# Decoder block on one core: the token mixer computed in one pass, or in two with a carried state

## The chip, the cores and the metric

The kernel runs on one core of one Trainium2 chip. The metric is the device time of one execution in microseconds (us). Five engines work side by side, each through its own instructions in order: TensorE (PE in the rows, PEld for its weight loads), VectorE (DVE), ScalarE (ACT), GpSimd (POOL) and SyncE (SP), which only issues DMAs here. They wait for one another through semaphores.

## The reference, cut to what matters

```python
h = concat([meta(16 rows), x(512 rows)])               # 528 x 1024, float32
z = rmsnorm(h) @ w_in                                  # 1024 x 6144
a, b, q, k, v, g, gate_c, gate_r = split(z)            # 512 512 512 512 1024 1024 1024 1024
c = a * sigmoid(b)                                     # causal depthwise convolution, 31 taps,
conv_out = silu(layernorm(conv31(c))) @ conv_proj      # over the tokens, 512 channels
# retention, 4 heads (dk 128, dv 256): q and k rotated by position; the weight of key j for
# query i is gamma_h ** (i - j) for j <= i. It can be carried as a state (dk x dv) per head.
ret_out = (rms(retention(q, k, v)) * silu(g)) @ ret_proj
h = h + (sigmoid(gate_c) * conv_out + sigmoid(gate_r) * ret_out) @ w_out
xn = rmsnorm(h)
# PEER, per token and head (8): 2 x 128 key scores, top 16 of each side, top 16 of the 256 sums
#   -> 16 of 16384 experts; softmax over them
# act = gelu(u_tab[expert] . xn);  out = sum over 8 x 16 of gate * act * v_tab[expert]
y = rmsnorm(h + out)[16:]
```

Each token reads 128 rows of `u_tab` and 128 rows of `v_tab`, 4 KB each.

## The kernel before, in words

The 512 tokens are four tiles of 128 (`NT`), and the 16 meta tokens come before them. The kernel has two stages.

**The mixer.** PE computes `z` piece by piece from twelve chunks of `w_in` (1024 x 512 each, 2 MB; list `weight_chunks`). A product of `w_in` is made of three products of halves: each weight is split into a high and a low part, ACT writes the high part (`high_part`, L825) and POOL the low part (L1378), half a chunk at a time (24 pieces), and PE multiplies high by high, low by high and high by low (`products`). `channels_first` makes b, a, q and k with channels on partitions, in two cuts of 264 tokens; `project` makes v, g, the gates gr and gc with tokens on partitions, one unit for each tile and each 512 columns. DVE rotates q and k (L1063 to L1065), runs the convolution as 31 multiply-adds for each of four channel groups (`convolve`, L1074), applies the decay to the scores (L1111) and scales the outputs (L1124). All of this is done for all 528 tokens at once. Then for tile 0 alone the projections rp (`ret_proj`), cp (`conv_proj`) and wo (`w_out`), the norm, and its queries and key scores (wq0, s0) follow.

**The gathers.** A group is one tile and one head: 32 groups (`GROUPS`), tile by tile. For each, DVE finds the experts (`route`), POOL issues 16 indirect DMAs for rows of u (L1403) and 16 for rows of v (L1409, one group behind), 128 rows each, into two rings of eight slots; DVE forms the 16 dot products (`dot`, L1303) and the weights (`weigh`, whose L1323 I take as the end of a group), and PE adds the weighted rows in four quarters (`add_rows`, L739). A group is routed two groups ahead.

**Work beside the gathers.** The function `background()` lists what the mixer still owes: rp, cp, the gate gr and wo of tiles 1 to 3 and their queries and scores (wq, s), each with a weight. From the weights it computes a place, that is a quarter of a group, at which PE, ACT and DVE each put the step into their own order: the first 30 of weight (`AHEAD`) at place -1, the rest spread so that the scores' first head is reached at quarter 22 (`HEADS_FROM`). Here plain float32 products are used; each shows as two PE instructions. The chunks come through two slots (`WSLOTS`) and one extra, each loaded by SP when the last unit that used its slot is done (`last_of`). PE's order in group 0 is: the remaining wq0 and s0, `turn_experts(0)`, place -1, then the quarters. DVE takes its part of place -1 after the dot products from k = 6 of group 0 on (`dve_beside_ahead`), the rest between dot products 2, 5, 10 and 13.

Eight PSUM banks are handed out in turn by `plan_banks`.

Of the kernel before, what the change touches and what calls it, by code (L numbers as in the profile page):

```python
# [26 lines left out]
NT = T // P  # L27
KD = D // P
# [7 lines left out]
HALF = L // 2  # L36
PH = 8
# [9 lines left out]
HEADS_FROM = 22  # L47
# [13 lines left out]
REST = range(1, NT)  # L61


def first_units():


    units = [("xT", 0, 0, "act")] + [("xT", t, i, "dve") for t in range(1, NT + 1) for i in range(2)]
    units += [("b", c, i, "act") for c in range(CT) for i in range(2)]
    units += [("a", c, i, "dve") for c in range(CT) for i in range(2)]
    units += [("q", h, 0, "dve") for h in range(HEADS)]  # L70
    units += [("k", h, i, "dve") for h in range(HEADS) for i in range(2)]
    units += [("v", n, t, "act") for n in range(2) for t in range(NT + 1)]
    units += [("g", n, t, "dve") for n in range(2) for t in range(NT)]
    for h in range(HEADS + 1):
        if h < HEADS:
            units += [("sc", h, j, "dve") for j in range(NT + 1)]
        if h > 0:
            units += [("pv", h - 1, i, "dve") for i in range(NT)]
    units += [("gr", 0, 0, "act")]
    units += [("gc", 0, t, "act") for t in range(NT)]  # L80
    units += [("mean", 0, 0, "dve")]
    units += [("gc", 1, t, "act") for t in range(NT)]
    units += [("var", 0, 0, "dve")]
    units += [("gr", 1, 0, "act")]
    units += [("oT", 0, i, "act") for i in range(2)]
    units += [(stage, n, 0, "dve") for stage in ("rp", "cp") for n in range(2)]
    units += [("mT", 0, i, "act") for i in range(2)]
    units += [("wo", n, 0, "dve") for n in range(2)]
    units += [("oT", t, i, "dve") for t in REST for i in range(2)]
    units += [("zT", 0, i, "act") for i in range(2)]  # L90
    for h in range(PH + 1):
        if h < PH:
            units += [("wq0", h, 0, "act")]
        if h > 0:
            units += [("s0", h - 1, 0, "act")]
    return units


def background():

    units = [("cp", n, t, "dve", 4) for t in REST for n in range(2)]
    for n in range(2):
        units += [("gr", n, t, "act", 8) for t in REST]
        units += [("rp", n, t, "dve", 8) for t in REST]
    units += [("mT", t, i, "act", 0.35) for t in REST for i in range(2)]
    units += [("wo", n, t, "dve", 8) for t in REST for n in range(2)]
    units += [("zT", t, i, "act", 0.35) for t in REST for i in range(2)]
    for hp in range(2 * PH + 1):  # L110
        if hp < 2 * PH:
            units += [("wq", hp, 0, "act", 6)]
        if hp > 0:
            units += [("s", hp - 1, 0, "act", 0.75)]
    head = 2 * (6 + 0.75)
    first_head = sum(u[4] for u in units if u[0] not in ("wq", "s")) + head
    at, steps = 0.0, []
    for stage, i, j, owner, weight in units:
        at += weight


        place = int(max(0.0, at - AHEAD) / (first_head - AHEAD) * HEADS_FROM)
# [4 lines left out]
        steps.append((place, "unit", stage, i, j, owner))  # L127
        if stage == "wo" and i == 1:
            steps += [(place, "act", "rms", j, 0, None), (place, "dve", "norm", j, 0, None)]

    return sorted(steps, key=lambda step: step[0])


def routed_in(h):

    return [1] if h == 0 else [2, 3] if h == 1 else [h + 2] if h + 2 < GROUPS else []


def plan_banks():
# [5 lines left out]
    for n, (stage, i, j, owner) in enumerate(first_units() + rest):  # L145
# [3 lines left out]
        bank = 2 + turn % (BANKS - 3) if beside else turn % BANKS  # L149
# [10 lines left out]
def weight_chunks():  # L160
# [3 lines left out]
    order += [("ret", 0, 0), ("ret", 1, 0), ("conv", 0, 0)]  # L164
    for turn in range(2):
        if turn:
            order += [("conv", 0, 1), ("in", 10, 1), ("ret", 0, 1), ("in", 11, 1), ("ret", 1, 1)]
# [1296 lines left out]
```

## Time and profile before

| | us |
|---|---|
| runs before: median of 3 (lowest, highest) | 1911.97 (1910.96, 1927.19) |
| the profiled execution | 1917.55 |
| its span | 1915.6 |

| engine | busy us | share | instructions |
|---|---|---|---|
| PE | 1105.7 | 58% | 4912 |
| DVE | 1281.9 | 67% | 2917 |
| ACT | 325.6 | 17% | 936 |
| POOL | 1185.0 | 62% | 1054 |

The span is the time from the first to the last instruction of the profiled execution; 1.95 us lie around it. No engine is busy all the time: the shares are means over two stages that differ, so they have to be read by stage.

### The profile page before, as it was taken

The numbers are of one execution on the slowest core, as the hardware profiler recorded it, in microseconds if no ns is written. First come the engines' busy times: TensorE is split into PE (matmuls) and PEld (weight loads), VectorE is DVE, ScalarE is ACT, GpSimd is POOL, SyncE is SP. The second block draws the span as 40 slices with busy tenths as digits, with TensorE's granted clock in tenths as the row PEclk, the third lists the DMA queues.
The fourth block names the chain that finished last, engine by engine and source line by source line (L and its number), as shares of the span: only waits on it lengthen the run. The fifth ranks groups of instructions, "written<-read, shape, count | busy, mean of one in ns | idle before, by whom it ended". The sixth has DMA issues, their size and how long they took to land.

```text
span 1915.6 us, 16168 instructions
## 1 busy us (share of the span) xinstructions
PE 1105.7 (58%) x4912; PEld 558.2 (29%) x4912; DVE 1281.9 (67%) x2917; ACT 325.6 (17%) x936; POOL 1185.0 (62%) x1054
## 2 busy tenths in 40 slices
PE   5999998998876666565555233343433334333334
PEld 5998656574322223222222000010100001000000
DVE  3189587337877665676776766677877777777541
ACT  4232222210211121112111000021000002100001
POOL 2442304104475657777777777777777777777773
PEclk8999989999988888777778656665566655665666
DMA  5222203658899899999999999999999999999996
GB/s 193 89 89 88 88 1 132 224 207 332 328 404 382 306 403 364 396 394 402 395 371 364 350 369 364 375 408 401 409 405 409 405 404 406 407 408 382 408 395 224
DMA packets 185430, 616.94 MB, mean 322 GB/s; under 512 B 17904, under 2 KB 20208, under 8 KB 185216
## 3 DMA queue, kind: packets, MB, share of 16 engines
q0 software_dynamic: 147456, 536.94, 72.1%
q1 hardware_dynamic: 37888, 78.97, 11.3%
q8 instruction: 40, 0.66, 0.1%
q14 instruction: 46, 0.38, 0.1%
HBM read 613.74 MB, written 2.10 MB: 321 GB/s over the span
## 4 chain that ended last, share of the span: by engine, by line
POOL 40%; PE 27%; issue 14%; DMA 11%; DVE 5%; ACT 2%; POOLq 0%; SPq 0%; DVEq 0%; ACTq 0%
POOL arena L1409 21%; POOL arena L1403 19%; PE bank L502 14%; DMA arena<-in_peer_v,arena 9%; PE bank L551 7%; PE bank L739 6%; DVE arena L1074 3%; DMA arena<-in_peer_u,arena 2%; PE bank L511 0%; ACT arena L795 0%; DVE arena L1111 0%; ACT arena L967 0%; DMA arena<-in_x 0%; ACT arena L781 0%; PE bank L713 0%
## 5 line engine op out<-in xcount | busy, mean ns | idle before, releaser
L739 PE MATMUL bank<-arena 128*32 128x512 f32 x2048 | 411.3, 946 | 735.1 <-DMA arena<-in_peer_v,arena 687.4
L1303 DVE CUSTOM_DVE_ANT_0 arena<-arena 128x1024 bf16<-128x1024 f32 x512 | 627.5, 1226 | 285.6 <-DMA arena<-in_peer_u,arena 272.7
L1409 POOL DMA_INDIRECT arena<-in_peer_v,arena x512 | 547.7, 1070 | 226.5 <-issue 145.5
L1403 POOL DMA_INDIRECT arena<-in_peer_u,arena x512 | 521.9, 1019 | 231.4 <-issue 154.0
L739 PEld LDWEIGHTS bank<-arena 128*32 128x32 f32 x2048 | 80.5, 147 | 967.1 <-issue 912.5
L502 PE MATMUL bank<-arena 128*128 128x512 f32 (+4 forms) x960 | 318.1, 488 | 17.9 <-DVE arena L1074 6.5
L1378 POOL TENSOR_TENSOR w_low<-w_whole,w_high 128x2048 fp32r<-128x2048 f32 x24 | 112.2, 4679 | 230.0 <-ACT w_high L825 230.0
L502 PEld LDWEIGHTS bank<-arena 128*128 128x128 f32 (+1 forms) x960 | 170.2, 205 | 173.0 <-issue 126.4
L1074 DVE SCALAR_TENSOR_TENSOR arena<-arena 128x512 f32<-128x512 f32 x120 | 132.7, 1106 | 4.7
L956 ACT ACTIVATE arena<-arena 128x16 f32<-128x16 f32 x32 | 6.9, 215 | 648.6 <-DVEq L1320 648.6
L795 ACT ACTIVATE arena<-bank 128x512 f32<-128x512 f32 (+4 forms) x100 | 49.9, 512 | 373.2 <-PE bank L502 294.5
L967 ACT ACTIVATE arena<-arena 128x32 f32<-128x32 f32 x512 | 112.0, 306 | 1.0
L551 PE MATMUL bank<-w_high,x_high 128*128 128x512 f32 x224 | 89.4, 399 | 1.8 <-POOL w_low L1378 1.8
L551 PE MATMUL bank<-w_low,x_high 128*128 128x512 f32 x224 | 88.6, 395 | 0.0
L551 PE MATMUL bank<-w_high,x_low 128*128 128x512 f32 x224 | 88.1, 393 | 0.0
L502 PE MATMUL bank<-x_high,w_high 128*128 128x264 f32 (+1 forms) x224 | 68.4, 305 | 5.5 <-DVE x_low L1049 5.5
L502 PE MATMUL bank<-x_high,w_low 128*128 128x264 f32 (+1 forms) x224 | 68.5, 306 | 0.0
L502 PE MATMUL bank<-x_low,w_high 128*128 128x264 f32 (+1 forms) x224 | 68.1, 304 | 0.0
L825 ACT ACTIVATE w_high<-w_whole 128x2048 fp32r<-128x2048 f32 x24 | 45.9, 1913 | 95.5 <-PE bank L551 49.9
L1213 DVE COPY arena<-arena 128x256 f32<-128x256 f32 x32 | 9.7, 304 | 65.1 <-ACTq L929 54.8
L551 PEld LDWEIGHTS bank<-w_high,x_high 128*128 128x128 f32 x224 | 42.0, 188 | 12.7 <-POOL w_low L1378 2.2
L502 PEld LDWEIGHTS bank<-x_high,w_high 128*128 128x128 f32 x224 | 43.4, 194 | 7.4 <-issue 5.9
(130 smaller groups left out, 1089.6 us busy)
## 6 DMA issues: line engine op xcount, KB each, us to landing
w_whole<-in_w_in SPq DMA_DIRECT2D x11, 2048.0 KB, 7.9
arena<-in_peer_wq SPq DMA_DIRECT2D x8, 2048.0 KB, 13.8
arena<-in_ret_proj SPq DMA_DIRECT2D x4, 2048.0 KB, 13.7
arena<-in_w_out SPq DMA_DIRECT2D x4, 2048.0 KB, 14.8
arena<-in_peer_u,arena POOLq DMA_INDIRECT x512, 7.0
arena<-in_peer_v,arena POOLq DMA_INDIRECT x512, 6.9
arena<-in_conv_proj SPq DMA_DIRECT2D x2, 2048.0 KB, 11.1
arena<-in_w_in SPq DMA_DIRECT2D x2, 2048.0 KB, 17.6
```

Source lines behind the costliest of these rows:

```text
L502: last = nc.tensor.matmul(out_ap, lhs, rhs, start=n == 0, stop=n == len(pairs) - 1)
L551: last = nc.tensor.matmul(bank, lhs, rhs, start=K == 0 and n == 0, stop=K == KD - 1 and n == 2)
L739: last = nc.tensor.matmul(y[n][32 * c:32 * c + 32, :], lhs_w[:, k, :], v_ring[:, k % SLOTS, n * N:(n + 1) * N], start=False, stop=False)
L795: A(dst, src, func).then_inc(emptied["act"], 1)
L825: A(high, raw, ACT.Copy).then_inc(whi_ready, 1)
L967: ins = A(lhs_w[:, k, :], place_mask[:, k // 4, :], ACT.Copy, scale=turned_w[:, k:k + 1])
L1074: ins = STT(cv[:, c, :], hb[:, c, w:w + T], cw[:, c, w:w + 1], cv[:, c, :], ALU.mult, ALU.add)
L1213: chain(nc.vector.tensor_copy(pair, scores[:, group * 2 * NK:(group + 1) * 2 * NK]))
L1303: nc.vector.tensor_tensor_reduce(out=junk, in0=u_ring[:, k % SLOTS, :], in1=xn2[:, group // PH, :], scale=1.0, scalar=0.0, op0=ALU.mult, o ...
L1378: nc.gpsimd.tensor_tensor(low, raw, high, ALU.subtract).then_inc(wlo_ready, 1)
L1403: nc.gpsimd.indirect_dma_start(u_ring[:, k % SLOTS, :], None, peer_u, bass.IndirectOffsetOnAxis(experts[:, at:at + 1], 0)).then_inc(u_in[k ...
L1409: nc.gpsimd.indirect_dma_start(v_ring[:, k % SLOTS, :], None, peer_v, bass.IndirectOffsetOnAxis(turned_e[:, at:at + 1], 0)).then_inc(v_in[ ...
```

## The change: two passes over the mixer

Pass one covers the meta tokens and tiles 0 and 1 (`FIRST`, `NA` = 2, `LA` = 272 tokens), as before but with one cut, and takes both tiles through rp, cp, wo, the norm, queries and scores. Its keys are turned (kz) and multiplied with the values into a state of 128 x 256 for each head (st). Pass two covers tiles 2 and 3 (`REST`): all of the mixer, from b to the scores, moves into `background()`, in plain float32 from a second loading of all twelve `w_in` chunks; its retention adds the product of q with the state, and its convolution starts from the last 30 columns of pass one. The 124 steps of this second convolution stand between the dot products from group 1 on, one after each. `HEADS_FROM` goes from 22 to 46. The order of chunks has 42 entries instead of 32; from the first `q` chunk on they alternate between two slots. In pass one three slots and three places for high parts are used. The arena is laid out anew.

```diff
-HEADS_FROM = 22
+HEADS_FROM = 46
-REST = range(1, NT)
+FIRST, REST = range(NA), range(NA, NT)
+HEAD_STEPS = [(0, 0), (1, 0), (0, 1), (1, 1)] + [(h, NA) for h in range(2, PH)]
 def first_units():
...
+    units += [("b", c, 0, "act") for c in range(CT)]
+    units += [("a", c, 0, "dve") for c in range(CT)]
+    units += [("xB", t, i, "act") for t in REST for i in range(2)]
...
+    units += [("v", n, t, "act") for n in range(2) for t in range(NA + 1)]
+    units += [("g", n, t, "dve") for n in range(2) for t in FIRST]
...
 def background():
-    units = [("cp", n, t, "dve", 4) for t in REST for n in range(2)]
+    units = [("b2", c, 0, "act", 3.7) for c in range(CT)] + [("a2", c, 0, "dve", 3.7) for c in range(CT)]
+    units += [("q2", h, 0, "dve", 3.7) for h in range(HEADS)] + [("k2", h, 0, "dve", 3.7) for h in range(HEADS)]
+    units += [("v2", n, t, "act", 7) for n in range(2) for t in REST]
+    units += [("g", n, t, "dve", 7) for n in range(2) for t in REST]
+    for h in range(HEADS + 2):
+        if h < HEADS:
+            units += [("sc2", h, 0, "dve", 2)]
...
+                units += [("pv2", h - 1, i, "dve", 2), ("act", "square_o", h - 1, i)]
...
+    units += [("gc", 0, t, "act", 7) for t in REST]
+    units += [("mean2", 0, 0, "dve", 2), ("act", "square_c", 0, 0)]
...
+        place = QUARTERS + int(max(0.0, at - AHEAD) / (first_head - AHEAD) * (HEADS_FROM - QUARTERS))
...
 def weight_chunks():
     order = [("in", n, 0) for n in (1, 0, 2, 3, 4, 5, 6, 7, 10, 8, 9, 11)]
+    slots = [0, 1, 2, 0, 1, 2, 0, 1, 3, 0, 1, 3]
+    order += [("ret", 0, 0), ("ret", 1, 0), ("conv", 0, 0), ("out", 0, 0), ("out", 1, 0)]
+    slots += [4, 0, 1, 5, 6]
+    order += [("q", n, 0) for n in range(4)]
+    order += [("in", n, 1) for n in (1, 0, 2, 3, 4, 5, 6, 7)]
+    order += [("in", 10, 1), ("ret", 0, 1), ("in", 11, 1), ("ret", 1, 1), ("in", 8, 1), ("in", 9, 1), ("conv", 0, 1)]
+    order += [("out", 0, 1), ("out", 1, 1)] + [("q", n, 1) for n in range(4)]
+    slots += [n % 2 for n in range(len(order) - len(slots))]
...
+            def add_state(h):
+                wait_emptied(pe, "kz", h)
+                bank = open_bank("st", h)
+                product(bank[:, 0:DV], [(k_tok[0:rows, h % 2, j, :], values[j][:, h * DV:(h + 1) * DV])
+                                        for j, (_, rows) in enumerate(key_tiles)]).then_inc(unit_done, 1)
...
+                elif stage in ("b2", "a2", "q2", "k2"):
+                    w = wait_chunk(pe, "in", {"b2": 1, "a2": 0, "q2": 2, "k2": 3}[stage], 1)
+                    bank = open_bank(stage, i)
+                    product(bank[:, 0:TB], [(w[:, k, i * P:(i + 1) * P], x_b[:, k, :]) for k in range(KD)]).then_inc(unit_done, 1)
...
+                    nc.tensor.matmul(bank[:, DV:2 * DV], q_b[:, i, (j - NA) * P:(j - NA + 1) * P], state[:, i, :], start=True, stop=True)
...
+            both("rp", 0)
+            both("cp", 0)
+            both("rp", 1)
             pe_unit("mT", 0, 0, 0)
+            both("cp", 1)
+            both("wo", 0)
+            pe_unit("mT", 1, 0, 0)
+            pe_unit("wo", 0, 1, 0)
             pe_unit("zT", 0, 0, 0)
+            pe_unit("wo", 1, 1, 0)
...
+            taps = convolve(link)
             for h in range(HEADS):
+                rotate(h, "q", h, q_a[:, h, :], cos_a[:, META:LA], sin_a[:, META:LA])
+                some(taps, 8)
...
+            taps = convolve(link)
             for h in range(GROUPS):
...
                     dot(h, k)
-                    if h == 0 and k >= 6:
-                        dve_beside_ahead(k - 6)
+                    if h == 0 and k >= 10:
+                        dve_beside_ahead(k - 10)
+                    if h >= 1:
+                        some(taps, 2 if k == 0 else 1)
...
-            wait_unit(pool, "oT", NT - 1, 1)
+            wait_unit(pool, "wo", 1, 1)
```

## Rows read from the trace of the kernel before

**Rows 1.** The page: DMA over 40 slices, then queues (packets, MB, share).

```profile
DMA  5222203658899899999999999999999999999996
...
q0 software_dynamic: 147456, 536.94, 72.1%
q1 hardware_dynamic: 37888, 78.97, 11.3%
```

**Rows 2.** Windows: stretch, length, busy PE, PEld, DVE, ACT, POOL; clock, DMA share, GB/s.

```profile
0.00:426.50 426.50, 385.52 (x1857) 299.43 (x1858) 244.46 (x327) 124.51 (x194) 115.28 (x30) 0.94 0.34 121
```

**Rows 3.** Windows: group 0, groups 1-5, 6-12, 13-16, 17-30.

```profile
426.50:484.40 57.90, 52.88 (x205) 30.47 (x204) 34.73 (x86) 7.57 (x17) 30.25 (x30) 0.94 0.89 342
484.40:745.30 260.90, 181.76 (x669) 74.83 (x671) 185.81 (x469) 46.35 (x138) 157.03 (x152) 0.86 0.95 360
745.30:1064.40 319.10, 173.40 (x802) 77.98 (x798) 224.97 (x570) 48.76 (x177) 249.28 (x223) 0.78 1.00 386
1064.40:1247.90 183.50, 61.25 (x277) 14.35 (x272) 128.02 (x324) 17.19 (x80) 144.16 (x129) 0.59 0.98 368
1247.90:1831.80 583.90, 217.70 (x973) 53.49 (x969) 440.50 (x1099) 69.85 (x292) 445.63 (x448) 0.60 1.02 405
```

**Rows 4.** Timeline, DVE: L1323 at the end of groups 0, 11 and 19.

```profile
484.36 0.18 DVE L1323 SCALAR_TENSOR_TENSOR arena<-arena 128x16 f32<-128x16 f32 x1 [10.00 <-ACT arena L956]
...
1018.71 0.18 DVE L1323 SCALAR_TENSOR_TENSOR arena<-arena 128x16 f32<-128x16 f32 x1 [0.34 <-ACT arena L956]
...
1373.38 0.18 DVE L1323 SCALAR_TENSOR_TENSOR arena<-arena 128x16 f32<-128x16 f32 x1 [0.34 <-ACT arena L956]
```

**Rows 5.** Chain that ended last: start, us, piece; b to k, v and g, rp/cp, wo.

```profile
27.43 95.09 PE bank L502 x672
122.53 100.38 PE bank L551 x432
...
357.83 20.88 PE bank L502 x48
382.04 14.02 PE bank L502 x32
```

**Rows 6.** One line's instructions: low parts on POOL, taps on DVE (ns min/median/max).

```profile
L1378 POOL TENSOR_TENSOR w_low<-w_whole,w_high x24: 4509/4621/5157, 20.2 to 338.0; 128x2048 fp32r<-128x2048 f32 x24
...
L1074 DVE SCALAR_TENSOR_TENSOR arena<-arena x120: 750/752/5152, 125.6 to 318.5; 128x512 f32<-128x512 f32 x120
```

**Rows 7.** Groups by form (busy us, mean ns | idle before): DVE at 256 columns.

```profile
L1124 DVE SCALAR_TENSOR_TENSOR arena<-bank,arena 128x256 f32<-128x256 f32 x16 | 7.7, 484 | 0.8 <-DVE arena L1122 0.2
L1063 DVE TENSOR_TENSOR arena<-bank,arena 128x264 f32<-128x264 f32 x8 | 3.5, 432 | 5.0 <-ACT arena L855 4.1 <-DVE arena L1065 0.6 <-PE bank L502 0.2
```

**Rows 8.** Windows: retention, and from tile 0's rp to its first scores.

```profile
222.80:282.50 59.70, 53.30 (x152) 29.00 (x152) 51.16 (x86) 15.11 (x48) 4.51 (x1) 0.83 0.10 36
357.80:413.10 55.30, 49.81 (x185) 29.41 (x186) 18.63 (x27) 8.17 (x13) 2.74 (x1) 0.94 0.63 237
```

**Rows 9.** Timeline: first scores, next queries, first gather, last DVE step of place -1.

```profile
413.08 0.61 PE L700 MATMUL bank<-arena 128*128 128x128 f32 x4
413.52 3.74 PE L502 MATMUL bank<-arena 128*128 128x128 f32 x32
...
426.54 1.12 POOL L1403 DMA_INDIRECT arena<-in_peer_u,arena  x1 [56.83 <-PE bank L502]
...
468.03 0.69 DVE L1167 TENSOR_TENSOR arena<-bank,arena 128x512 f32<-128x512 f32 x1 [1.11 <-PE bank L502]
```

**Rows 10.** Waits: us in total, times, longest; the page's row of DMA issues.

```profile
POOL arena L1409 <- PE bank L739: 66.0, 39, 15.3
...
arena<-in_w_out SPq DMA_DIRECT2D x4, 2048.0 KB, 14.8
```

**Rows 11.** One line's instructions: the dot product, and the issue of u rows.

```profile
L1303 DVE CUSTOM_DVE_ANT_0 arena<-arena x512: 1210/1225/1299, 432.3 to 1873.3; 128x1024 bf16<-128x1024 f32 x171
...
L1403 POOL DMA_INDIRECT arena<-in_peer_u,arena x512: 933/938/1986, 426.5 to 1865.4; - x171
```

More of the change, by code:

```diff
@@ L35 @@
 N = 512
-HALF = L // 2
 PH = 8
@@ L126, in background, with scores_before @@
             place = -1
[L127 to L131, printed above, removed]
+        if len(unit) == 5:
+            steps.append((place, "unit", *unit[:4]))
+        else:
+            steps.append((place, unit[0], unit[1], unit[2], unit[3], unit[0]))
+    return steps
 def routed_in(h):
     return [1] if h == 0 else [2, 3] if h == 1 else [h + 2] if h + 2 < GROUPS else []
+def scores_before(group):
+    t, h = group // PH, group % PH
+    if t >= NA:
+        return len(HEAD_STEPS) + (h + 1)
+    return HEAD_STEPS.index((h, t) if h < 2 else (h, NA)) + 1
 def plan_banks():
@@ new lines, in _, with first_queries @@
+            pe_unit("wo", 1, 1, 0)
+            def first_queries(n):
+                h, t = HEAD_STEPS[n]
+                wait_emptied(pe, "zT", min(t, NA - 1), 1)
+                w = wait_chunk(pe, "q", h // 2)
+                bank = open_bank("wqA", h, t)
+                cols = slice(0, TA) if t == NA else slice(t * P, (t + 1) * P)
+                width = cols.stop - cols.start
+                for side in range(2):
+                    m = h % 2 * 2 + side
+                    last = product(bank[:, side * width:(side + 1) * width], [(w[:, k, m * P:(m + 1) * P], o_a[:, k, cols]) for k in range(KD)])
+                last.then_inc(unit_done, 1)
@@ new lines, in turn_experts @@
+            def turn_experts(group):
+                if group > 0:
+                    pe.wait_ge(turned_e_ready, group)
+                pe.wait_ge(wide_e_ready, group + 1)
+                nc.tensor.matmul(bank_e, wide_e, pick, start=True, stop=True).then_inc(bank_e_ready, 1)
+            for n in range(len(HEAD_STEPS)):
+                if n == 2:
+                    pe_unit("zT", 1, 0, 0)
+                first_queries(n)
+                if n > 0:
+                    first_scores(n - 1)
+                if n == 4:
+                    wait_emptied(pe, *plan["before the turns"])
+                    turn_experts(0)
@@ L705, in _ @@
+            first_scores(len(HEAD_STEPS) - 1)
             y = [banks[0], banks[1]]
-            for before in plan["before the sum"] + [plan["before the turns"]]:
+            for before in plan["before the sum"]:
                 wait_emptied(pe, *before)
```

979 lines of the change are left out of this document (581 added, 398 removed), and 3 rows, old and new, of the table last_of.

## The prediction

> **What bounds the kernel now.** I read the windows by stage first, then the queues, then the chain. Up to the first gather at 426.5 us PE is busy for 385.5 of 426.5 us and DMA for a third of the time [rows 2]: a PE stage. From there the picture turns: the DMA line of the page stands at 8 or 9 tenths to the end, where it was 0 to 6 before [rows 1]. The gather queue took 72.1% of the span, 1381 us for 1024 gathers, so 43.2 us for a group of 32; the other queue took 11.3%, 216 us for 78.97 MB, so 5.75 us for a chunk of 2.1 MB [rows 1]. The highest share seen is 1.02, in groups 17 to 30, and there a group takes 583.9 / 14 = 41.7 us [rows 3], which is 43.2 / 1.02 within 2%. So the second stage is a DMA stage, and its floor is (43.2 x groups + 5.75 x chunks) / 1.02. Against it: groups 1 to 5, in which SP issues six chunks, 246 us, taken 260.9, a loss of 3.0 a group; groups 6 to 12, two chunks, 311, taken 319.1, a loss of 1.2; groups 13 to 16, no chunks, 169, taken 183.5, a loss of 3.5 [rows 3]. The question is thus: how much earlier do gathers start, and how much more must pass through the DMA queues after that.
>
> **The time to the first gather: 426.5 becomes 339.** PE starts b at 27.4 [rows 5], after four tiles of x are turned and split; with two tiles I take 21. b, a, q and k are 672 products in 95.1 us, v and g 432 in 100.4, 0.232 each [rows 5]. For 272 columns they are 384, about 48 us if alone, and 240, 56 us. That would end g at 125 instead of 222.8. But the 24 low parts on POOL stay, at 4.62 us each, and DVE's taps lengthen from 0.752 to as much as 5.152 us beside them [rows 6]: a tap that meets a low part waits for its end. The rule for it is in the Trainium skill, SBUF — State Buffer, "Who interferes with whom": a VectorE instruction with two SBUF inputs contends with a GpSimd instruction that reads SBUF, and one of them blocks fully. The trace agrees: 5.152 is a low part's 4.62 and a rest of its own. By the rule, as by the row, the sum has 339; without it 317, below.
> So DVE and POOL add up. I follow them from the end of a, at 47: 88 taps of 256 columns before the gates, each between half of 0.752 and the 0.484 of the 256-column form [rows 6, 7], 0.45 and 0.04 of hand-over, 43 us; eight rotations of three instructions at 0.432 [rows 7], with gaps 12; and 12 low parts in that time, 55. 47 + 43 + 12 + 55 = 157, later than PE's g, whose units also wait for banks (138); four gates, 160. If taps and low parts did not exclude each other, PE's 138 would count, 22 us less.
> Retention took 59.7 us with DVE busy for 51.2 of them [rows 8]. Now it has 12 score tiles of 0.4, 16 taps and 8 outputs of 0.8: 5 + 8 + 7, 20 us; 180. Gates gr and gc: 192 products of 0.232, 45 us, with the states, turned keys, mean and variance 12 (some thirty small plain products at 0.22 an instruction): 237. The convolution's last 20 taps fall beside this. Then rp and cp of a tile are 20.9 us and wo 14.0 [rows 5]; for two tiles 69.8, transposes and waits 11.5: 318. Two first query steps at 3.6 [rows 9]: 325.5. From the first scores to the first gather it is 426.54 - 413.08 = 13.5 [rows 9]: **339**. Before, the stretch from rp to the scores was 55.3 [rows 8], now some 88: the second tile is what pass one pays. Bounds: 317 without the exclusion, 355 if PE's clock, which was 0.83 in the retention of before [rows 8], falls in the new waits.
>
> **Group 0: 57.9 becomes 80.5.** Its last DVE step of place -1 came 41.5 us after the first gather [rows 9]. PE's order decides it: after the first scores it has two query steps of 3.6, six of two tiles' width at 7.2, nine score units of 0.6 to 1.2, a transposed tile, 62 us; then b2 and a2, eight units of 16 instructions at 0.22, 28 us. The last a2 stands 90 us behind the first scores, 76 behind the first gather; dots 14 and 15 and the weights follow. Their chunks are not late: b2's load starts when the wq of head 5 is done and lands in about 14.8 us [rows 10], behind which two more steps run. The end of group 0 is at 419.5, where it was 484.36 [rows 4]: 65 us ahead.
>
> **Groups 1 to 11: 534.3 [rows 4] become 592.** Ten more chunks are loaded in all, and cp, wo and the rest move down the list: 16 chunks fall here, half of x and some small tables. Floor (475.2 + 92 + 3) / 1.02 = 559. To this I add the 3.0 us a group that groups 1 to 5 lose, 33. Who could be above it? PE: background products of some 240 us over 10.5 groups, 23 a group, beside the sums of rows: not the bound, but the reason why v slots come free late, as the 66.0 us say that POOL waited for L739 [rows 10]. DVE: 31.5 us busy in a group of the late stretch [rows 3], 16 taps of 0.49 more, 8, and 3.5 for the new units: 43 of 51 us, so the taps, which I cost at nothing, are covered by waits for u rows; without that cover they cost their 60 us. POOL: 32 issues at 0.938 and a gap of 0.3 [rows 11], 40. Bounds 559 and 625 (5 us a group lost).
>
> **Groups 12 to 19: 354.7 [rows 4] become 366.** Queries and scores for two tiles, with two or three chunks left: floor 353, and 1.6 a group as groups 6 to 12 lose. **Groups 20 to 31 and the end**, 542.2, stay.
>
> **Sum.** 339 + 80.5 + 592 + 366 + 542 = 1919.5 against the span of 1915.6; with the 1.95 around it 1921.5 against 1917.55 of its own execution: plus 4. That execution was 5.6 above the median of the runs. Forecast: the median plus 3, **1915**. Of 87 us won before the first gather, 22 go in group 0, 58 in weights loaded again and their losses, 11 in the later scores. The range of this case alone is 1895 to 1938.
>
> **Rivals.**
> *The loss of 3 us a group goes* (chance 0.23). The new steps are smaller: sixteen units of 3.5 us where before all were 7 or more, six of weight in a quarter instead of seven, and scores due two groups earlier than needed. For it: groups 6 to 12 lose 1.2 only. Against: twice as many places where DVE waits for PE. It gives 33 less, 1882.
> *Pass one is PE's after all* (0.12): the taps fit in POOL's waits for high parts. 22 less, 1893. Against it stands the 5.152 [rows 6].
> *Slower: the issue stays slow to the end* (0.23). In groups 13 to 16 nothing was left beside the gathers, and yet a group took 45.9 against 41.7 after; DMA share 0.98 [rows 3]. POOL's issues there run back to back, but some are 1.9 instead of 0.94 [rows 11]: I take it that they meet a dot product of 1.225 us and end with it. A queue that is full spaces the u rows so that dots and issues do not meet; it took four groups with nothing else running to come to that. The background now ends in group 19, not 12. If it isn't full by group 20, twelve groups cost 4.2 more each: 50, 1965. It decides at group 20: share 1.02 or below 0.99.
> *The change doesn't do what it says* would be that the first gather stays near 426, as 24 low parts of 4.62 are only 111 us; that needs POOL to be the bound, and it was busy for 115 of 426 [rows 2]. I give it nothing.
>
> **Numbers.** The forecast has 0.42. About 1%, 19 us, is what can be told from no change here. Faster by more: the first rival, half of the second, a little of the forecast's own range, 0.31. Slower: the third and the upper end of the forecast, 0.28. Within: 0.41. The range leaves 0.1 on each side: 1873 to 1960.
>
> **What would show it.** First gather at 339 (317: no exclusion); taps of pass one with a median near 0.4 and a maximum near 5; end of group 0 at 420, with DVE waiting for a2's units; groups 1 to 11 at 53.8 each with a DMA share of 0.95 to 1.0; after group 20 41.7 each. The forecast is wrong in its middle if DVE, not DMA, sets the groups with taps: then L1303's counterpart no longer waits for u rows and the share falls under 0.9.

## The result, and the profile after

The changed kernel takes 1926.99 us (median of 20 runs, 1915.55 to 1948.46) where the kernel before takes 1916.12 in the same sitting: ratio 1.006, 95% interval 1.0038 to 1.0082. That is 0.6% slower, inside the 1% that counted as no change: 11 us more than the kernel before, where the forecast had 3 more, and 12 us above the 1915 of the forecast. Its profiled execution has a span of 1929.5 us.

The page of the changed kernel, the same three rows as [rows 1]:

```profile
DMA  7331441879999769998999999999999999999996
...
q0 software_dynamic: 147456, 536.94, 71.6%
q1 hardware_dynamic: 48736, 99.43, 14.1%
```

The gathers cost what they did: 0.716 x 1929.5 = 1381 us of DMA time before and after. The other queue grew from 216 to 272 us, as 78.97 MB became 99.43. The line of tenths is at 7 or more from its 8th slice, where before it was at 8 from the 10th, but it has a dent (7, 6) in the 14th and 15th, 627 to 724 us, that before did not have.

Windows of the changed kernel (stretch, length, busy PE, PEld, DVE, ACT, POOL; granted clock, DMA share, GB/s): up to the first gather, group 0, groups 1 to 4, 5 and 6, 7 and 8, 9 to 11, 12 to 19, 20 to 30:

```profile
0.00:339.10 339.10, 291.79 (x1334) 215.34 (x1335) 191.48 (x283) 111.83 (x172) 111.49 (x30) 0.93 0.39 137
339.10:421.30 82.20, 76.28 (x368) 66.33 (x366) 32.51 (x84) 12.16 (x22) 27.63 (x24) 0.98 0.74 272
...
421.30:628.40 207.10, 132.28 (x518) 62.14 (x519) 182.00 (x459) 29.95 (x107) 148.00 (x127) 0.80 0.98 378
628.40:758.00 129.60, 67.43 (x272) 31.76 (x274) 95.92 (x238) 26.55 (x77) 75.47 (x67) 0.76 0.80 302
758.00:860.90 102.90, 68.37 (x248) 25.64 (x244) 76.25 (x187) 16.15 (x49) 72.92 (x64) 0.83 1.02 400
860.90:1025.50 164.60, 108.87 (x420) 47.18 (x415) 114.57 (x277) 35.93 (x99) 97.05 (x91) 0.83 0.94 359
1025.50:1380.80 355.30, 180.18 (x840) 85.13 (x836) 258.91 (x652) 49.94 (x196) 267.53 (x257) 0.67 1.02 397
1380.80:1844.00 463.20, 169.65 (x762) 41.22 (x757) 342.80 (x854) 52.00 (x226) 355.86 (x351) 0.59 1.02 399
```

Read the last but one column first. Groups 1 to 4, 7 and 8 keep the DMA queues full (0.98, 1.02). Groups 5 and 6 do not: 0.80, 129.6 us for two groups. Nor do 9 to 11, at 0.94. No engine is busy in groups 5 and 6 for more than three quarters of the time: DVE for 95.92 of 129.60 us, PE for 67.43. Such a stretch is a chain of waits, and the timeline shows it. PE in groups 5 and 6, then POOL, then PE and POOL at the end of group 11 (start, us, what, and in brackets the idle time before it and who ended it):

```profile
638.92 1.19 PE L758 MATMUL bank<-arena 128*128 128x256 f32 x2 [8.15 <-issue]
675.30 1.19 PE L758 MATMUL bank<-arena 128*128 128x256 f32 x2 [9.86 <-DVEq L1459]
704.30 3.68 PE L589 MATMUL bank<-arena 128*128 128x128 f32 x16 [23.07 <-DVE arena L1434]
...
710.74 0.93 POOL L1700 DMA_INDIRECT arena<-in_peer_v,arena  x1 [16.37 <-PE bank L894]
...
1006.62 1.75 PE L589 MATMUL bank<-arena 128*128 128x128 f32 x7 [16.04 <-DVE arena L1427]
...
1011.23 0.94 POOL L1700 DMA_INDIRECT arena<-in_peer_v,arena  x1 [16.47 <-PE bank L894]
```

L758 is pass two's product with v, L589 a transpose, L1434 and L1427 are DVE's scaling of a head's outputs and its last norm. PE comes to a place of the list behind a quarter of the sums of rows; DVE comes to the same place some five dot products later (behind dot 10 where PE's is near dot 4). If the next step of PE needs what DVE does in that place, PE stands still, 23.07 us at 704.30. Behind it in its queue stand the sums of rows (L894) that would free v slots, so POOL stops at its next v row, 16.37 us, and with it the u rows, which it issues in the same queue. The trace has this in sum (engine waited for: us, times, longest):

```profile
DVE arena L1598 <- DMA arena<-in_peer_u,arena: 306.0, 275, 7.8
...
POOL arena L1700 <- PE bank L894: 137.5, 54, 16.5
...
DVE arena L1444 <- PE bank L580: 40.6, 4, 35.5
```

The second row answers to the 66.0 of [rows 10]: 71.5 us more.

The same four stretches in the kernel before, groups 1 to 4, 5 and 6, 7 and 8, 9 to 11:

```profile
484.40:688.80 204.40, 151.85 (x536) 60.28 (x535) 151.15 (x385) 33.65 (x104) 124.79 (x121) 0.87 0.94 358
688.80:791.90 103.10, 53.70 (x244) 25.31 (x244) 66.56 (x166) 18.84 (x58) 68.72 (x64) 0.78 0.99 380
791.90:883.90 92.00, 50.46 (x230) 22.24 (x233) 63.98 (x163) 12.31 (x49) 71.98 (x64) 0.78 1.02 398
883.90:1018.70 134.80, 74.30 (x348) 33.52 (x344) 97.21 (x245) 23.55 (x79) 104.81 (x94) 0.79 0.99 381
```

Share times length is the DMA work of a stretch. Over 1.02, the highest share of the prediction, it gives the floor of the stretch, and what the stretch took above its floor I call its loss. For groups 1 to 11 together:

| | DMA work | floor | taken | loss |
|---|---|---|---|---|
| before | 521 | 511 | 534 | 23 |
| changed | 566 | 555 | 604 | 49 |

Shares have two decimals, so these sums hold to about 3 us. Of the 70 us that these groups grew by, 44 are DMA work and 26 are loss.

### The profile page after: what moved, and what is told of

It is laid out like the page before. It is cut to its first block, busy times and chain, and to the rows that moved or that the text cites. A ratio compares the mean times of both kernels' runs of the same rounds, so it can differ in the third digit from the quotient of the medians.

```text
span 1929.5 us, 16410 instructions
## 1 busy us (share of the span) xinstructions
PE 1127.3 (58%) x4884; PEld 582.4 (30%) x4884; DVE 1317.8 (68%) x3077; ACT 345.9 (18%) x987; POOL 1202.6 (62%) x1053
## 3 DMA queue, kind: packets, MB, share of 16 engines
q1 hardware_dynamic: 48736, 99.43, 14.1%
## 4 chain that ended last, share of the span: by engine, by line
POOL 38%; PE 21%; issue 15%; DMA 13%; DVE 12%; ACT 2%; SPq 0%; POOLq 0%; DVEq 0%; ACTq 0%
POOL arena L1700 20%; POOL arena L1694 18%; PE bank L580 12%; DMA arena<-in_peer_v,arena 10%; PE bank L894 5%; DVE arena L1311 5%; PE bank L628 2%; DVE arena L1598 2%; DMA arena<-in_peer_u,arena 2%; PE bank L589 1%; DVE arena L1300 1%; DMA w_whole<-in_w_in 0%; ACT arena L1198 0%; PE bank L844 0%; ACT arena L948 0%
## 5 line engine op out<-in xcount | busy, mean ns | idle before, releaser
L1598 DVE CUSTOM_DVE_ANT_0 arena<-arena 128x1024 bf16<-128x1024 f32 x512 | 627.5, 1226 | 317.1 <-DMA arena<-in_peer_u,arena 306.0
L894 PE MATMUL bank<-arena 128*32 128x512 f32 x2048 | 404.4, 931 | 643.6 <-DMA arena<-in_peer_v,arena 598.1
L580 PE MATMUL bank<-arena 128*128 128x256 f32 (+3 forms) x1528 | 487.0, 475 | 17.3 <-DVE arena L1397 6.2
L580 PEld LDWEIGHTS bank<-arena 128*128 128x128 f32 (+1 forms) x1528 | 290.3, 202 | 223.1 <-issue 183.8
L894 PEld LDWEIGHTS bank<-arena 128*32 128x32 f32 x2048 | 79.0, 146 | 868.0 <-issue 808.8
L1311 DVE SCALAR_TENSOR_TENSOR arena<-arena 128x256 f32<-128x256 f32 x240 | 171.1, 713 | 10.0 <-DVE arena L1354 0.2
L948 ACT ACTIVATE arena<-bank 128x512 f32<-128x512 f32 (+3 forms) x118 | 57.5, 503 | 447.3 <-PE bank L580 343.9
L628 PE MATMUL bank<-w_high,x_high 128*128 128x512 f32 x144 | 59.8, 416 | 10.8 <-POOL w_low L1677 10.8
L628 PE MATMUL bank<-w_high,x_low 128*128 128x512 f32 x144 | 58.5, 406 | 0.0
L589 PE MATMUL bank<-arena 128*128 128x128 f32 x128 | 21.5, 331 | 53.3 <-DVE arena L1434 23.1
L1598 DVE DVE_READ_ACCUMULATOR2_ANT arena<- 128x1 f32 x512 | 42.0, 82 | 0.0
L580 PE MATMUL bank<-x_high,w_high 128*128 128x272 f32 (+1 forms) x128 | 37.9, 296 | 6.6 <-DVE x_low L1283 6.6
L580 PE MATMUL bank<-x_low,w_high 128*128 128x272 f32 (+1 forms) x128 | 37.7, 295 | 0.0
L580 PE MATMUL bank<-x_high,w_low 128*128 128x272 f32 (+1 forms) x128 | 37.6, 294 | 0.0
L589 PEld LDWEIGHTS bank<-arena 128*128 128x128 f32 x128 | 18.7, 173 | 57.7 <-DVE arena L1434 23.5
```

Source lines behind the costliest of these rows:

```text
L580: last = nc.tensor.matmul(out_ap, lhs, rhs, start=n == 0, stop=n == len(pairs) - 1)
L589: last = nc.tensor.transpose(bank[:, i * P:(i + 1) * P], src[:, k * P:(k + 1) * P], ident)
L628: last = nc.tensor.matmul(bank, lhs, rhs, start=K == 0 and n == 0, stop=K == KD - 1 and n == 2)
L894: last = nc.tensor.matmul(y[n][32 * c:32 * c + 32, :], lhs_w[:, k, :], v_ring[:, k % SLOTS, n * N:(n + 1) * N], start=False, stop=False)
L948: A(dst, src, func).then_inc(emptied["act"], 1)
L1311: ins = STT(cv[:, c, :], h_a[:, c, w:w + TA], cw[:, c, w:w + 1], cv[:, c, :], ALU.mult, ALU.add)
```

## Experiments

Twelve kernels ran. Edits are against the changed kernel. "Ratio" is to the kernel before in the same sitting, with its 95% interval. The columns are worked out from each kernel's own trace, from the first gather and from the ends of groups (the counterpart of L1323); "rest" runs to the end of the span. Each row of columns is one execution, and executions differ. Up to the first gather all kernels but `before` and e4 have the changed kernel's code, and they took 334.4 to 341.7 us; from group 20 on all of them run the same steps, and "rest" is 537.9 to 553.3 us. In groups 1 to 11, e4 repeats the changed kernel's code, 3.6 us apart. Differences of a few us in one column show nothing.

```
kernel                     ratio (interval)         first  group groups groups groups groups 12-19  rest   1-11
                                                    gather   0    1-4    5-6    7-8   9-11
before                     1                        426.5   57.9  204.4  103.1   92.0  134.8  354.7  542.2  534.3
changed                    1.006  (1.0038, 1.0082)  339.1   82.2  207.1  129.6  102.9  164.6  355.3  548.7  604.2
e1_no_second_taps          1.0028 (0.9993, 1.0062)  335.2   83.6  200.2  121.7  103.3  169.2  359.0  546.6  594.4
e2_small_reloads           1.0042 (0.9998, 1.0085)  335.0   83.7  202.7  124.9   98.9  168.8  350.2  551.3  595.3
e3_short_products          1.001  (0.998, 1.0039)   335.0   69.3  204.5  124.4  104.3  171.5  350.5  550.4  604.7
e4_no_first_taps           0.9897 (0.9845, 0.9948)  297.5   82.7  206.2  128.1  103.5  170.0  351.1  543.4  607.8
e5_ahead0                  0.9968 (0.9942, 0.9994)  335.9   54.5  204.7  126.6  106.5  169.2  355.8  548.7  607.0
e6_spread_retention        1.0061 (1.0032, 1.0091)  338.0   83.3  205.4  106.2  111.6  164.0  368.2  537.9  587.2
e9_gaps                    1.0027 (1.0, 1.0054)     341.7   82.1  212.5  111.8  105.5  152.4  362.5  547.0  582.2
e11_gaps_ahead0            0.9829 (0.9794, 0.9865)  334.6   54.7  212.6  106.9  109.3  152.9  359.9  549.6  581.7
e12_gaps_late_taps         0.9743 (0.9699, 0.9788)  335.3   54.3  209.7  105.7  106.9  152.9  360.5  538.4  575.2
e13_three_at_once          0.981  (0.9766, 0.9855)  335.1   65.5  187.9  119.7   95.9  172.2  354.5  552.7  575.7
e14_vector_places_earlier  0.97   (0.965, 0.9749)   334.4   54.4  207.6  105.2  104.6  150.5  359.7  539.3  568.0
e16_both_causes            0.9509 (0.9459, 0.9559)  338.7   53.3  184.0   92.4   99.5  142.9  359.9  553.3  518.8
```

### One suspect at a time

**Second taps out.**

```diff
-            def convolve(step):
+            def convolve(step, first=1):
-                    for w in range(1, TAPS):
+                    for w in range(first, TAPS):
-            taps = convolve(link)
+            taps = convolve(link, TAPS - 1)
```

> Left out of the changed kernel: 116 of the 124 steps of the second convolution (two of 31 remain for each channel group). Theory: in the groups with taps VectorE's taps fall into its waits for u rows, except in groups 1 and 2, where the trace shows no such wait; 33 taps of 0.49 there, so 10 to 16 us less, a ratio to the kernel before near 1.000. Rival: VectorE sets the pace of all groups with taps; then 116 x 0.49 = 57 us less, ratio near 0.977.

Groups 1 and 2 fell from 58.7 and 50.2 us to 53.3 and 48.9; the others moved by 3 us together, and DVE's wait for u rows rose from 306.0 to 360.2 us. So 116 taps, 56 us of DVE, gave 10 us, about 7 of it in the first two groups: elsewhere they were covered. The ratio, 1.0028, is near the expected 1.000, but its interval overlaps that of the changed kernel.

**Reloads cut to an eighth.**

```diff
-                sp.dma_start(dst, src.rearrange("(k p) n -> p k n", p=P)).then_inc(w_in_slot[slot], 16)
+                src = src.rearrange("(k p) n -> p k n", p=P)
+                if chunks[c][2] == 1 and name == "in" and n < 10:
+                    dst, src = dst[:, 0:1, :], src[:, 0:1, :]
+                sp.dma_start(dst, src).then_inc(w_in_slot[slot], 16)
```

> Left out: seven eighths of each of the ten w_in chunks that the change loads a second time (1/8 of the bytes and packets, same order and waits). Theory: groups 1 to 11 stand on the DMA queues, so 10 x 5.03 / 1.02 = 49 us less, ratio near 0.981. Rival: the order of TensorE's work sets them and the reloads ride along; then less than 15 us, ratio above 0.998.

Its page has the transfers gone (the row of the other queue):

```profile
q1 hardware_dynamic: 39776, 81.08, 11.7%
```

11.7% of 1915.5 is 224 us for 272: 48 us of DMA work less. The expected 49 us and the ratio of 0.981 missed; the ratio is 1.0042, and groups 1 to 11 are 9 us shorter. The edit took less from these groups than was expected of it. Their four windows in this run:

```profile
418.70:621.40 202.70, 131.86 (x528) 62.51 (x532) 181.84 (x459) 29.98 (x108) 150.18 (x127) 0.83 0.93 341
621.40:746.30 124.90, 64.98 (x268) 30.63 (x264) 96.00 (x239) 26.57 (x77) 74.27 (x67) 0.78 0.83 310
746.30:845.20 98.90, 68.06 (x244) 25.70 (x240) 76.21 (x187) 16.12 (x48) 73.64 (x62) 0.85 0.99 383
845.20:1014.00 168.80, 109.52 (x421) 47.42 (x417) 114.66 (x278) 35.93 (x99) 99.56 (x93) 0.82 0.92 350
```

That is 545 us of DMA work for 566, 21 less. Another 15 lay in group 0, which took its 83 us as before while its share fell from 0.74 to 0.55, and the gather queue took 72.7% of this span, 1393 us for 1381. Where DMA was the bound (groups 7 and 8, share 1.02) 4 us came back. In groups 1 to 4 the share sank from 0.98 to 0.93 instead, with DVE busy for 181.84 of 202.70 us. The "58 in weights loaded again and their losses" of the prediction can't be had back by this cut alone.

**Products cut.**

```diff
-                    kd = len(lhs)
+                    kd = len(lhs) if turn == 0 else 2
-                    product(bank[:, 0:TB], [(w[:, k, i * P:(i + 1) * P], x_b[:, k, :]) for k in range(KD)]).then_inc(unit_done, 1)
+                    product(bank[:, 0:TB], [(w[:, k, i * P:(i + 1) * P], x_b[:, k, :]) for k in range(2)]).then_inc(unit_done, 1)
```

> Left out: three quarters of the products of pass two from b to wo (two of eight, or of four for the convolution's projection two, steps of the sum), queries and scores whole; all loads, banks and waits stay. Theory: TensorE does not set the groups, it only releases v rows late; groups 1 to 11 fall from 604 to between their floor of 559 and 575, and group 0 by its 21 us of b2 and a2; together 50 to 65 us, ratio 0.972 to 0.980. Rival: TensorE is the bound in groups 1 to 11; then they fall below 545 and the ratio below 0.965. Second rival: the loss comes from VectorE and the retention's exchange alone; then only group 0 gains, ratio near 0.995.

Group 0 lost 13 us, groups 1 to 11 nothing: 604.7 for 604.2. The expected 559 to 575 and its ratio missed, and so did the rival in which TensorE is the bound; the second rival, that only group 0 gains, fits. TensorE's amount of work, by itself, is not what groups 1 to 11 pay for. PE's busy time in groups 1 to 4 fell from 132.3 to 82.9 us, and the granted clock went down with it, 0.68 in groups 1 to 4 and 0.70 in 7 and 8 for 0.80 and 0.83.

**First taps out.**

The same `first` in `convolve`, and in pass one

```diff
             wait_emptied(dve, "a", CT - 1)
-            taps = convolve(link)
+            taps = convolve(link, TAPS - 1)
```

> Left out: 116 of the 124 steps of the first convolution. Theory: the taps and the low parts on GpSimd exclude each other, and their sum ends pass one's VectorE work at 158; without them TensorE's own 138 counts, and the first gather comes near 317, 22 us earlier, ratio near 0.995. Rival: the taps fit into GpSimd's pauses and something else holds pass one; first gather later than 332, ratio above 1.002.

The last gate on DVE, in the changed kernel and without the taps:

```profile
160.97 0.69 DVE L1337 TENSOR_TENSOR arena<-bank,arena 128x512 f32<-128x512 f32 x1 [0.21 <-DVE arena L1337]
```

```profile
129.88 0.69 DVE L1337 TENSOR_TENSOR arena<-bank,arena 128x512 f32<-128x512 f32 x1 [2.08 <-ACT arena L1030]
```

In the first DVE is its own bound; in the second it waits for ScalarE, which waits for PE's g. The taps cost 31 us up to here and 9 more in the retention (26.6 us become 17.9), and the first gather comes at 297.5, 41.6 us before that of the changed kernel's profile and 37 to 44 before those of the other kernels with its code; 22 were expected. The groups behind it are as long as ever, 607.8.

### Late places

The theory from here on: in groups 5, 6 and 9 to 11, PE waits in order for DVE and ScalarE, as the timeline above shows. Against it stood the rival that the plain sum of the work sets them.

**No steps ahead of the first places.** `AHEAD = 30` becomes `AHEAD = 0`.

> The units of the second b and a no longer stand ahead of the first places (AHEAD 0 for 30): all of them now start at place 0. Nothing is left out. By the theory of late places (TensorE's step of a place waits in order for what VectorE and ScalarE do late in their places), group 0 loses its 40 us of waiting for TensorE and falls from 82 to about 50 us, but the same units crowd the next groups: groups 1 to 11 grow from 604 to about 620 to 630, and the whole is 10 to 20 us faster than the changed kernel, ratio 0.995 to 1.000. By the rival, that the sum of the work alone sets groups 0 to 11, the whole stays within 5 us of the changed kernel, ratio 1.004 to 1.008.

The end of group 0 in this run:

```profile
390.39 0.17 DVE L1618 SCALAR_TENSOR_TENSOR arena<-arena 128x16 f32<-128x16 f32 x1 [0.34 <-ACT arena L1187]
```

421.28 in the changed kernel. The 35.5 us for which DVE waited for the first a2, with dot products queued behind, are gone: group 0 is 28 us shorter, and groups 1 to 11 pay only 3 of it where some 20 were expected. The ratio, 0.9968, is in its expected range. One thing of the expectation is not so: the second convolution starts in group 1, before a2 is written in this order, and adds up old values. It runs the same instructions; the same holds for e11_gaps_ahead0. e12 mends it.

**Retention spread.**

```diff
-HEADS_FROM = 46
+HEADS_FROM = 51
-            units += [("sc2", h, 0, "dve", 2)]
+            units += [("sc2", h, 0, "dve", 4)]
-                units += [("pv2", h - 1, i, "dve", 2), ("act", "square_o", h - 1, i)]
+                units += [("pv2", h - 1, i, "dve", 5), ("act", "square_o", h - 1, i)]
```

> The units of the second retention are set further apart (scores of a head weigh 4 for 2, products with v 5 for 2), and the heads' projection may start only at place 51. Nothing is left out. By the theory of late places, groups 5 and 6, where TensorE waited 23, 10, 10 and 8 us in order behind VectorE and ScalarE, fall from 63 + 66 to about 53 + 54 us, and the steps that follow come later without a loss of their own but one at the joining places: 15 to 20 us less than the changed kernel, ratio 0.995 to 0.998. By the rival, that these waits only mark where an overload is paid, the loss appears in the groups behind and the ratio stays 1.003 to 1.008.

Groups 5 and 6 did as the theory has it, 129.6 to 106.2. The rest of it missed: 9 us came back in groups 7 and 8 and 13 in groups 12 to 19, into which the list now reaches, and the ratio did not move. The DMA work of groups 1 to 11 fell from 566 to 553 us here, so most of their 17 us was only put off with the chunks. The rival had this part right.

**Gaps between writer and reader.** The last edit, and

```diff
+GAPS = {("oT", 2, 0): 10, ("var2", 0, 0): 7, ("cp", 0, 2): 7, ("mT", 2, 0): 10, ("zT", 2, 0): 12}
     for unit in units:
+        at += GAPS.get(unit[:3], 0)
```

(the sum of the gaps is added to `first_head`).

> As the run with the spread retention, and beside it free places stand between a step of VectorE or ScalarE and the step of TensorE that reads it, at five points (transposes of the outputs, the variance, the gated heads, their transposes, the transposes of z). Nothing is left out. By the theory of late places, the waits of TensorE in groups 5, 6, 9, 10 and 11 go: groups 1 to 11 fall from 604 to 555 to 565 us, ratio 0.975 to 0.985. By the rival of a sum of work, they stay above 590 and the ratio above 0.998.

Missed by half: 22 us of the 40 to 50 in groups 1 to 11, 7 given back behind them. Against the run before it, whose edits it holds, groups 1 to 11 fell by 5 us only. PE's waits in this run, groups 1 to 11 and a little to each side, rows of its view of waits:

```profile
PE bank L898 <- ACT arena L1202: 59.8, 6, 21.0
...
PE bank L593 <- DVE arena L1438: 10.4, 1, 10.4
```

The wait for DVE's scaling fell from 23.1 to 10.4 us. But the sums of rows (L898) wait 59.8 us for ScalarE, which places the weights of the rows; I take it to be itself behind late places. In the changed kernel that wait is 36.9 us, and with the spread retention alone 69.9: it came with the spreading, and the gaps took 10 us of it back. A wait taken from one engine came up at the next.

**Both.** The edits of the last run, and `AHEAD = 0`.

> The gaps and the spread retention together with AHEAD 0. Nothing is left out. By the theory of late places, group 0 falls by 30 us and the groups behind hold some of it: groups 0 to 11 together 620 to 640 us for the changed kernel's 686, ratio 0.965 to 0.98. By the rival of a sum of work, no better than the run with the gaps alone.

Groups 0 to 11 take 636 us for 686, as expected; the ratio, 0.983, lies just above the expected 0.965 to 0.98. Both gains hold side by side.

**The same with its taps in time.**

```diff
-                    if h >= 1:
-                        some(taps, 2 if k == 0 else 1)
+                    if h > 2 or (h == 2 and k >= 6):
+                        some(taps, 2 if k in (0, 8) else 1)
```

> The gaps, the spread retention and AHEAD 0 as before, but the second convolution's taps start in group 2 behind the seventh dot product, when its input is written. Nothing is left out. By the theory of late places it keeps the time of the run with gaps and AHEAD 0 (1880), give or take 8 us: groups 1 and 2 give back some 3 us each, groups 8 and 9 take some. Ratio 0.98 to 0.988. By the rival, that those 37 us came from taps that ran early, it is back above 0.995.

The ratio is 0.974, below the expected 0.98 to 0.988, with every tap on its own input; the rival, that the gain came from taps that ran early, is out. Against the run before it groups 1 to 11 are 6.5 us shorter and the rest, where the code is the same, 11 us; that second part can only be scatter.

**DVE's places earlier.**

```diff
-                    if h > 0 and k == 2:
-                    if h > 0 and k == 5:
-                    if k == 10:
-                    if k == 13:
+                    if h > 0 and k == 1:
+                    if h > 0 and k == 4:
+                    if k == 7:
+                    if k == 11:
```

> The run with gaps and late taps, but VectorE takes its places behind dot products 1, 4, 7 and 11 of a group for 2, 5, 10 and 13. Nothing is left out. By the theory of late places, TensorE waits some 3 to 8 us less at each step that reads what VectorE wrote in its place, and groups 1 to 11 lose another 10 to 20 us, ratio 0.97 to 0.98. By the rival, that VectorE then comes before TensorE's step of the same place and waits there itself, with the dot products behind it, groups 1 to 11 grow by 10 us or more and the ratio is above 0.985.

The ratio, 0.970, is as expected. Groups 1 to 11 took 7 us less, under the 10 to 20 expected and not far above scatter. DVE's waits for ScalarE in these groups grew from 6.0 to 9.9 us, and none for PE came up, so the rival's wait did not arise. The view of waits of this run and of the one before it, the row that stood at 137.5:

```profile
POOL arena L1704 <- PE bank L898: 102.5, 45, 14.4
```

```profile
POOL arena L1704 <- PE bank L898: 121.5, 48, 14.3
```

The windows of its groups 1 to 4, 5 and 6, 7 and 8, 9 to 11:

```profile
388.90:596.50 207.60, 156.44 (x639) 85.69 (x640) 172.94 (x441) 33.56 (x112) 140.74 (x123) 0.89 0.97 375
596.50:701.70 105.20, 44.41 (x211) 17.93 (x209) 94.90 (x235) 21.61 (x68) 71.38 (x60) 0.73 0.92 346
701.70:806.30 104.60, 79.30 (x259) 32.04 (x256) 84.23 (x206) 20.49 (x56) 77.64 (x67) 0.81 1.00 379
806.30:956.80 150.50, 108.35 (x390) 42.74 (x392) 113.16 (x277) 32.41 (x90) 107.35 (x97) 0.84 1.01 397
```

Their DMA work is 555 us, the floor 544 and the loss 24, where the changed kernel had 49 and the kernel before 23. So of the 36 us by which groups 1 to 11 are shorter than in the changed kernel, 25 are loss taken away and 11 are DMA work that moved behind them.

This kernel leaves nothing out, takes 1862.49 us (median of 6), 0.970 (0.965 to 0.975) of the kernel before, and is the fastest of those that leave nothing out. It is the change itself with its list of places put right. Of the 74 us between its profiled execution and the changed kernel's, 14 lie in stretches with the same code, before the first gather and from group 20 on, and are scatter.

### Two causes

**Three suspects at once.** The edits of the first three runs together.

> The changed kernel with three things left out at once that had been left out one by one: the second convolution's taps, seven eighths of ten reloaded chunks of weights, and the greater part of TensorE's products in the second pass. By the theory that groups 1 to 11 lose to waits in order, groups 1 to 11 stay at 585 to 600 us and the ratio at 0.99 to 0.998. By the rival, that the three stand in for one another and each alone therefore shows nothing, groups 1 to 11 fall below 560 us and the ratio below 0.98.

Windows of groups 1 to 4, 5 and 6, 7 and 8, 9 to 11:

```profile
400.60:588.50 187.90, 78.68 (x332) 26.46 (x336) 153.01 (x399) 29.92 (x107) 142.06 (x129) 0.69 0.98 373
588.50:708.20 119.70, 51.45 (x220) 23.08 (x216) 79.74 (x205) 26.58 (x78) 70.97 (x64) 0.70 0.85 324
708.20:804.10 95.90, 44.74 (x172) 13.65 (x168) 65.79 (x166) 16.12 (x48) 71.83 (x65) 0.73 1.02 397
804.10:976.30 172.20, 77.75 (x332) 33.42 (x328) 114.68 (x278) 36.03 (x99) 96.68 (x93) 0.71 0.90 343
```

575.7 lies between both expectations, and the rows say why. Groups 1 to 4, 7 and 8 fell by 26 us, more than any cut alone gave them (8 at most): there the limits do stand in for one another. It is also what their DMA work fell by, from 308 to 282 us, at shares of 0.98 and 1.02. Groups 5, 6 and 9 to 11 took 291.9 us for 294.2: with far less to do on PE and DVE, and share 0.85 and 0.90, they still wait. Groups 1 to 11 together have a DMA work of 539 us, a floor of 528 and a loss of 48, as the changed kernel has 49.

**Both removed.** These three cuts on the kernel with DVE's places earlier.

> The run with VectorE's earlier places, and with the three things left out at once as well: the second convolution's taps, seven eighths of ten reloaded chunks of weights, and the greater part of TensorE's products in the second pass. If groups 1 to 11 of the changed kernel lose by two causes that add (waits in order in groups 5, 6, 9, 10 and 11, an overload that three kinds of work share in the others), all of them come near the 44 us of groups 2 to 4 of the run with three at once: groups 1 to 11 together 490 to 525 us for 604, ratio 0.935 to 0.95. If the overload only moves when the waits go, they stay above 550 us and the ratio above 0.96.

The same four stretches:

```profile
392.00:576.00 184.00, 90.79 (x356) 34.35 (x357) 153.85 (x402) 33.55 (x112) 134.50 (x122) 0.71 0.96 365
576.00:668.40 92.40, 41.82 (x197) 16.77 (x201) 78.04 (x199) 21.62 (x68) 66.07 (x60) 0.72 0.98 376
668.40:767.90 99.50, 49.84 (x188) 16.98 (x184) 67.35 (x170) 20.49 (x56) 70.34 (x66) 0.69 1.01 395
767.90:910.80 142.90, 72.66 (x292) 25.47 (x288) 111.24 (x272) 32.42 (x90) 103.75 (x96) 0.73 1.01 399
```

518.8 us, in the expected 490 to 525; the ratio, 0.951, is just above its bound. The share is 0.96 or more everywhere. The three cuts gave 28 us in the changed kernel and 49 on top of the mended list. Most of this difference is DMA work. Here it is 512 us for 555, which takes 42 us off the floor and leaves 7 of the 49 for the loss; in the changed kernel the same cuts took 27 off the floor and 1 off the loss. Group 0 has the rest of the cut there: its share times its length fell from 61 to 41 us, here only from 56 to 50. So with all three cuts made, groups 1 to 11 give back about the DMA work that is gone from them, in either list.

## Why the prediction was right, and where it was not

The ratio fell where the likeliest case had it, within 1%, and 1927 is in the range. The sum was 1919.5 and the span is 1929.5; part of the closeness is luck, as misses of 12 and 11 us cancel below. By its steps, against the changed kernel's trace:

**First gather at 339: right**, 339.09, though to the tenth only by chance, as other executions of the same code had it from 334.4 on. On the way PE's b began at 21.7 (21), the gates ended at 161.7 (160), the retention at 188.3 (180), the first scores stood at 325.7 (325.5). The retention took 26.6 us for 20, and the way from it to the first scores 8 us less than the sum had, which hid that.

```profile
339.09 1.08 POOL L1694 DMA_INDIRECT arena<-in_peer_u,arena  x1 [106.22 <-DVE arena L1559]
```

And the taps of pass one, the instructions of their line (ns min/median/max, first and last start):

```profile
L1311 DVE SCALAR_TENSOR_TENSOR arena<-arena x120: 483/485/4948, 56.3 to 202.7; 128x256 f32<-128x256 f32 x120
```

The median is half a microsecond, the maximum about a low part's length. 120 taps took 112.9 us here and 58.2 in pass two, where no low part runs: 55 us longer. The prediction had 55 us for the stretch up to the gates alone. There 85 taps took 83.8 us where 0.485 each would be 41.2, so 43 us longer. What made up for it: the rotations of q, with the first taps behind them, began at 53.8, behind a wait of 5.0 us for ScalarE, where the sum starts at 47; and two-input steps of the rotations met low parts as well, the longest 4.3 us. The rule that it weighed, the Trainium skill's SBUF — State Buffer, "Who interferes with whom", holds in this trace. **The alternative seems mis-sized**: "PE's 138 would count, 22 us less". Without taps the gates end at 130.6, not 138; ScalarE's wait behind the rotations, 30.1 us, falls to 12.7, which fits q's and k's banks being free sooner. That would be 31 us less, not 22, up to the gates. But e4 takes out the taps whole, not the exclusion alone, and its 41.6 us hold the taps of the retention too, so what the exclusion alone costs no run shows.

**Group 0, 80.5: right**, 82.2, with the mechanism named: DVE waited for a2's units, 35.5 us at once. What it did not say is that this wait bought almost nothing: e5 took it out for 3 us later on.

**Groups 1 to 11, 592: the step that failed.** They took 604.2. The floor is as it was put: 555 us, where 559 stood. The term above the floor is wrong in size and in kind. "3.0 us a group, 33" was carried over from [rows 3] as if it were spread; it measured 49, of which 28 lie in groups 5 and 6, 13 in 9 to 11 and 8 in 1 to 4. For the 41 in groups 5, 6 and 9 to 11 the runs point to PE's waits in order: they stay when work is cut (e3, e13), and the loss falls to 24 when only the places move (e14). The prediction had seen the row for it, POOL waiting for L739 for 66.0 us [rows 10], but put it down to PE's amount of work, which e3 excludes. Its attribution, "58 in weights loaded again and their losses", is fair in kind: 44 of the 70 us are DMA work and 26 are loss, but e2 shows that the reloads alone can't be taken back for that price. "PE: not the bound" held; "the taps are covered" held but for about 7 us in groups 1 and 2.

**Groups 12 to 19, 366: too long by 11.** They took 355.3 at a share of 1.02, so the loss of 1.6 a group, taken from groups 6 to 12 of before, did not arise. (For those groups the prediction first has a floor of 311 and a loss of 1.2; its own formula gives 308 and 1.6.) My reading is that scores have no writer on DVE whom PE must await; no run tests it. This miss and the 12 us above cancel, by luck. **Groups 20 to the end, 542**: 548.7. Their last three groups took 43 to 45 us in this execution and 41 in e12's with the same code there (538.4 in all), so I count this as scatter, and that was only observed.

**The rivals.** The loss of 3 us a group did not go, it grew. Pass one was not PE's. The issue that stays slow to the end did not come: the share of groups 20 to 30 is 1.02 and a group took 463.2 / 11 = 42.1 us. Smaller steps were given as a reason *for* a gain ("six of weight in a quarter instead of seven"); what counted was how near a reader stands behind its writer in the list, which the weights do not hold.

**Open.** What is left between e14 (568.0 in groups 1 to 11) and e16 (518.8) wasn't taken apart into reloads, taps and products on the mended list; only the sum of DMA work points to the reloads. The loss of 24 us that e14 keeps is unexplained. ScalarE's late places were only seen (59.8 us in e9, 38.4 in e14), not moved. And the kernel before, whose own list of places was never touched, might gain by the same edits: 0.970 is the ratio of the two passes and a better list together, not the worth of two passes.

## What to carry to other kernels

When steps are laid into places between the parts of a loop, look up at which point of the loop each engine comes to its place: a reader on an engine that comes early must stand a place or two behind its writer on one that comes late, or the whole queue behind it stands. If a stage shows several resources near their limits, taking away one tells little: here the cuts gave 10, 9 and 0 us by themselves and 28 together. And before judging such a cut, look up how much of it falls into the stretch at all. Lastly, a step put ahead "to have it done" costs its full wait if an in-order engine with urgent work has to take part in it.

## What was not expected of the hardware

21 us of DMA work taken out of groups 1 to 11 alone left a share of 0.93 for 0.98 in the first four of them and a gain of 9 us over all eleven. The granted clock fell with the amount of TensorE's work, from 0.83 to 0.70 in groups 7 and 8, where PE's busy time went from 68.4 to 45.6 us as products were cut to a quarter of their depth, and the time of these groups did not change (102.9 and 104.3 us).
